# Narrow weight quarters moved from four heads to the last head and the SSD stages

## What was changed

All heads but the last get the plan with 16 narrow quarters. The four units that heads 3, 7, 11 and 14 held besides (z 1, z 2, z 3, mix_ssd 3) go to the last head (z 1), to SSD group 0 (mix_ssd 3, z 2) and to group 1 (z 3). In group 2 the number of narrow quarters stays at 32, with 8 behind its last wide quarter where there were 12; groups 0 and 1 have 16 there (16 and 12 before). The last head and groups 0 to 2 have 32, 48, 48 and 32 narrow quarters (16, 16, 32 and 32 before). The SiLU of z is done by group at the head of each group, where one SiLU over all of z stood in group 0. The stream behind quarter 628 is as it was.

```diff
-G_PLAN_TWO = ("", "", "1111", "111", "111", "111", "111", "NNNNNNNN", "11", "1", "1", "NNNNNNNN", "11", "11", "NNNNNNNN",
-              "11", "11", "NNNNNNNN", "11", "11", "")
-G_SECOND = {3: ("z", 1), 7: ("z", 2), 11: ("z", 3), 14: ("mix_ssd", 3)}
-G_PLAN_LAST = ("W", "W", "W", "W", "NNNN", "W", "W", "W", "W", "NNNN", "W", "W", "WW", "W", "NNNN", "W", "W", "WW",
-               "W", "NNNN", "WW")
+G_PLAN_LAST = ("W", "W", "W", "W", "NNNNNNNN", "W", "W", "W", "W", "NNNNNNNN", "W", "W", "WW", "W", "NNNNNNNN", "W", "W",
+               "WW", "W", "NNNNNNNN", "WW")
 S_PLANS = (
     (),
-    ("WWWW", "WWWW", "WWWW", "WWWW", "WWWW", "NNNNNNNN", "NNNNNNNN", ""),
-    ("WWWWNNNN", "WWWWNNNNNNNN", "WWWWNNNNNNNN", "WWWW", "WWWW", "NNNNNNNN", "NNNN", ""),
-    ("WWWWNNNN", "WWWWNNNNNNNN", "WWWWNNNNNNNN", "WWWW", "WWWW", "NNNNNNNN", "NNNN", ""),
+    ("WWWWNNNNNNNN", "WWWWNNNNNNNN", "WWWWNNNNNNNN", "WWWWNNNNNNNN", "WWWW", "NNNNNNNN", "NNNNNNNN", ""),
+    ("WWWWNNNNNNNN", "WWWWNNNNNNNN", "WWWWNNNNNNNN", "WWWWNNNNNNNN", "WWWW", "NNNNNNNN", "NNNNNNNN", ""),
+    ("WWWWNNNN", "WWWWNNNNNNNN", "WWWWNNNNNNNN", "WWWWNNNN", "WWWW", "NNNNNNNN", "", ""),
     ("NNNN", "NNNN", "NNNN", "NNNN", "NNNNNNNN", "NNNNNNNN", "", ""))
...
-    return G_PLAN_LAST if h == GDN_HEADS - 1 else G_PLAN_TWO if h in G_SECOND else G_PLAN
+    return G_PLAN_LAST if h == GDN_HEADS - 1 else G_PLAN
...
-_narrow = {1: unit("branch_gdn", 0), 2: unit("branch_gdn", 1) + unit("branch_gdn", 2),
-           3: EARLY_QUARTERS[0] + EARLY_QUARTERS[1], 4: unit("branch_gdn", 3) + EARLY_QUARTERS[2]}
+_narrow = {0: unit("z", 0) + unit("z", 1), 1: unit("mix_ssd", 3) + unit("z", 2) + unit("branch_gdn", 0),
+           2: unit("z", 3) + unit("branch_gdn", 1) + unit("branch_gdn", 2), 3: EARLY_QUARTERS[0] + EARLY_QUARTERS[1],
+           4: unit("branch_gdn", 3) + EARLY_QUARTERS[2]}
...
                 A(c_own, cv_c, ACT.Silu).then_inc(K["s_silu"], 1)
+                of_group = slice(XB * g, XB * (g + 1))
+                act.wait_ge(K["narrow_in"], COUNT[UNIT_NO["z", g]])
+                A(z_all[:, of_group, :], z_all[:, of_group, :], ACT.Silu).then_inc(K["silus"], 1)
                 fill(0)
...
-                    act.wait_ge(K["narrow_in"], COUNT[UNIT_NO["z", SSD_GROUPS - 1]])
-                    A(flat(z_all), flat(z_all), ACT.Silu).then_inc(K["silus"], 1)
...
-                dve.wait_ge(K["silus"], 2)
+                dve.wait_ge(K["silus"], g + 2 if g else 1)
```

More of the change, by code:

```diff
@@ L115 @@
     G_STARTS.append(len(QUARTERS))
-    weave(g_plan(_h), unit("k", _h + 1) + unit("v", _h + 1),
-          unit(_kind, _n) + (unit(*G_SECOND[_h]) if _h in G_SECOND else []))
+    weave(g_plan(_h), unit("k", _h + 1) + unit("v", _h + 1), unit(_kind, _n))
 EARLY = []
@@ L130 @@
         _wide += unit("x", XB * _g + _b)
-    weave(S_PLANS[_g] if _g else G_PLAN_LAST, _wide, _narrow[_g] if _g else unit("z", 0))
+    weave(S_PLANS[_g] if _g else G_PLAN_LAST, _wide, _narrow[_g])
 S_STARTS.append(len(QUARTERS))
@@ L1047, in group_s @@
                 fill(3)
-                of_group = slice(XB * g, XB * (g + 1))
                 act.wait_ge(K["y_part"], 4 * g + 1)
@@ L1470, in group_s @@
                     dve.wait_ge(K["o_part"], 2)
-                    dve.wait_ge(K["silus"], 1)
+                    dve.wait_ge(K["silus"], 2)
                     V.tensor_tensor(flat(o_all), flat(o_all), flat(o_gate), ALU.mult).then_inc(K["o_part"], 1)
@@ L1494, in _ @@
                 dve.wait_ge(K["narrow_in"], COUNT[UNIT_NO["branch_ssd", part]])
-                dve.wait_ge(K["silus"], 3)
+                dve.wait_ge(K["silus"], 6)
                 V.tensor_tensor(branch[:, :, ks, :], branch[:, :, ks, :], mix[:, :, ks, :], ALU.mult).then_inc(K["m_part"], 1)
```

## The program it belongs to

```python
def _hybrid_mixer(h, w_in, ...):
    proj = h @ w_in
    z, xbc, dt_raw, qkv, gate, a_raw, b_raw, merge_logits = jnp.split(proj, IN_SPLITS, axis=-1)
    ...
    xbc = jax.nn.silu(_causal_dwconv(front_pad(xbc), ssd_conv_w) + ssd_conv_b) * valid
    ...
    y = _ssd_chunked(xs, dt, A, ...) + ssd_D[:, None] * xs
    y_ssd = _group_rmsnorm(y * jax.nn.silu(z), ssd_norm_w)
    ...
    o = _gated_delta_chunked(q, k, v, g, beta)[:, pad:]
    o = _rmsnorm(o, gdn_norm_w) * jax.nn.silu(gate).reshape(b, l, GDN_HEADS, GDN_DV)
    y_gdn = o.reshape(b, l, GDN_DVW)
    gate_ssd, gate_gdn = jnp.split(merge_logits, N_BRANCH, axis=-1)
    m = jax.nn.sigmoid(gate_ssd) * (y_ssd @ w_branch_ssd) + jax.nn.sigmoid(gate_gdn) * (y_gdn @ w_branch_gdn)
    return m @ w_out
# layer: h += _hybrid_mixer(_rmsnorm(h)); h += _peer(_rmsnorm(h)); then a final norm
```

## Where the time went without the edit

| | before |
|---|---|
| time, median of 3 runs | 1080.95 us (1080.19 to 1082.76) |
| profiled execution: time, span | 1079.62 us, 1077.8 us |
| PE busy | 925.3 us (86%) |
| DVE, ACT, POOL busy | 466.5, 280.2, 160.5 us |
| queue of the weight stream (q1) | 214.46 MB, 61.5% |
| heads 0 to 15 end (copy of a head's output) | 99.9 to 586.6 us |
| product of a group with z, groups 0 to 3 | 628.5 to 747.6 us |

### Profiler output for the unedited kernel

The page is one execution under the profiler, slowest core; times in us unless marked ns, Lnnn a source line. Parts: engine busy times, 40 slices in busy tenths (PEclk is TensorE's granted clock), DMA queues, the critical chain, the costliest instruction groups (busy, mean ns, idle before and its releaser), DMA issues.

```text
span 1077.8 us, 28351 instructions; the slowest of 8 cores (1071.0 to 1077.8 us)
## 1 busy us (share of the span) xinstructions
PE 925.3 (86%) x12365; PEld 617.7 (57%) x12365; DVE 466.5 (43%) x1209; ACT 280.2 (26%) x668; POOL 160.5 (15%) x234
## 2 busy tenths in 40 slices
PE   1889999999999999999999999998677658665665
PEld 0557777777777777777766576768435432222221
DVE  5255554555545545455442343323101455434333
ACT  5333333343333333333310311303101001000001
POOL 0031112222201122222010000000000034332310
PEclk9989999999999999999999999999656665555555
DMA  9977767977799776997776459797999989999997
GB/s 281 343 151 223 233 201 222 308 231 220 223 276 287 217 206 209 323 256 236 252 246 214 123 183 324 242 303 256 340 327 339 325 270 340 343 340 330 342 341 249
DMA packets 69659, 287.55 MB, mean 267 GB/s; under 512 B 7968, under 2 KB 8032, under 8 KB 61216
## 3 DMA queue, kind: packets, MB, share of 16 engines
q1 hardware_dynamic: 58896, 214.46, 61.5%
q0 software_dynamic: 10464, 71.05, 21.6%
q10 hardware_dynamic: 176, 0.23, 0.1%
HBM read 285.34 MB, written 0.36 MB: 265 GB/s over the span
## 4 chain that ended last, share of the span: by engine, by line
PE 65%; DMA 26%; DVE 4%; issue 2%; ACT 2%; SPq 0%; POOL 0%; POOLq 0%; DVEq 0%; ACTq 0%
PE ps_low L445 20%; PE ps_high L445 20%; DMA ring<-up,arena 15%; DMA ring<-w_stream 10%; PE ps_low L499 10%; PE ps_high L452 4%; PE ps_low L452 1%; DMA arena<-const 1%; PE ps_low L827 1%; PE ps_low L527 1%; PE ps_low L601 1%; DVE arena L1369 1%; PE ps_low L608 1%; PE ps_low L639 1%; PE ps_high L820 1%
## 5 line engine op out<-in xcount | busy, mean ns | idle before, releaser
L445 PE MATMUL ps_high<-arena,ring 128*64 128x272 f32 x1728 | 233.1, 398 | 5.3 <-DVE arena L1159 5.3
L499 PE MATMUL ps_low<-ring,arena 128*32 128x128 f32 (+1 forms) x4032 | 189.1, 313 | 34.9 <-DMA ring<-w_stream 30.9
L445 PE MATMUL ps_low<-arena,ring 128*64 128x272 f32 x1664 | 213.0, 400 | 0.0
L499 PEld LDWEIGHTS ps_low<-ring,arena 128*32 128x32 f32 (+1 forms) x4032 | 131.5, 122 | 77.1 <-DMA ring<-w_stream 36.4
L445 PEld LDWEIGHTS ps_high<-arena,ring 128*64 128x64 f32 x1728 | 127.0, 138 | 50.2 <-DVE arena L1159 6.1
L445 PEld LDWEIGHTS ps_low<-arena,ring 128*64 128x64 f32 x1664 | 121.3, 139 | 54.1 <-issue 6.4
L1665 DVE SCALAR_TENSOR_TENSOR arena<-arena,ps_high 128x2048 f32<-128x2048 f32 x32 | 73.2, 2288 | 102.2 <-PE ps_high L820 102.2
L827 PE MATMUL ps_low<-ring,arena 128*32 128x512 f32 x256 | 61.9, 1058 | 55.7 <-DMA ring<-up,arena 45.3
L1207 DVE SCALAR_TENSOR_TENSOR arena<-arena 128x272 f32<-128x272 f32 (+1 forms) x216 | 92.0, 453 | 3.8
L1743 POOL DMA_INDIRECT arena<-down,arena x32 | 30.1, 941 | 403.2 <-DVE arena L1626 317.2
L820 PEld LDWEIGHTS ps_high<-hf_hl,token_of 64*128 64x128 f32 x128 | 37.0, 318 | 64.0 <-issue 38.3
(11 more groups left out here) (271 smaller groups left out, 1049.4 us busy)
## 6 DMA issues: line engine op xcount, KB each, us to landing
ring<-w_stream SPq DMA_DIRECT2D x402, 512.0 KB, 8.6
arena<-gcs_scratch POOLq DMA_DIRECT2D x16, 192.0 KB, 7.3
arena<-xT SPq DMA_DIRECT2D x4, 544.0 KB, 8.7
arena<-const SPq DMA_DIRECT2D x1, 1024.0 KB, 13.9
arena<-gcs_scratch POOLq DMA_DIRECT2D x1, 512.0 KB, 17.3
arena<-down,arena POOLq DMA_INDIRECT x32, 33.0
ring<-up,arena POOLq DMA_INDIRECT x32, 34.2
arena<-xT POOLq DMA_DIRECT2D x1, 256.0 KB, 10.5
```

What stands on the lines that cost most here:

```text
L445: last = mm(out[g, :], lhsT[:, g], rhs, start=start, stop=stop)
L499: last = mm(out[j * width:(j + 1) * width, to:to + cols], tokens, ring[:, half % RING, at:at + cols], start=start, stop=(part == KT - 1 or ...
```

## Measured

The edit saved 0.67% of the run time.

| | before | after |
|---|---|---|
| time, median of 4 runs | 1081.36 us | 1074.48 us |
| ratio to before, 95% interval | | 0.9933 (0.9915 to 0.9951) |
| span of the profiled execution | 1077.8 us | 1071.2 us |
| span of the eight cores | 1071.0 to 1077.8 us | 1064.7 to 1071.2 us |
| PE busy | 925.3 us | 919.8 us |

The kernel is faster by 0.67%, 7.2 us (5.3 to 9.2).

What follows compares the result with a forecast made beforehand. TensorE bounds up to about 735 us, the weight stream behind about 750 us. Stream 3.2 us less against 0.9 us more TensorE work sums to -2.2 us: 1078.7 us predicted, range 1074.5 to 1082.5.

Steps and rivals of the forecast that it cites:

- The move alone pays nothing, 16 narrow quarters cost the same wherever they run: Moving 64 narrow quarters out of four heads gains no TensorE time: 16 cost 3.70 us anywhere, 0.23 each.
- TensorE is busy for 41 to 42 us of every 42, in rich heads or not: Heads: TensorE sets the pace up to about 735 us, busy 41 to 42 us of every 42 us window.
- Gaps in the four heads: Heads losing filler: gaps open by about as much as small stage gaps (0.8 us in 650 to 670) may close.
- The switch to the stream's pace: Behind group 2's last wide quarter, 8 narrow quarters instead of 12: 3.2 us less stream, 0.9 us more TensorE, sum -2.2 us.
- The danger named: SSD groups 0 and 1: at 304 GB/s the ring ends some 7 quarters short, 5.5 us more stream, 1084 us; slower 0.14.
- The SiLU of z by group: SSD groups: the split z SiLU lies on ScalarE, which has room; no time was put on it.
- the wait behind the Square: The one wait near the z SiLU, 1.0 us, is for the Square ahead of it and stays.

Runs made afterwards that it cites:

- the light stream: Kernel before, with transfers issued during heads 3, 7, 11 and 14 bringing only the first of their two quarters, TensorE's instructions unchanged: ratio 0.9963 (0.9946 to 0.9981).
- run 58: Not a follow-up run: the words are "in a torn run 58 records", 58 matmul records of narrow quarters in head 7, kernel before, shown as 1.93 us busy.

## Review

### Why the prediction was wrong

**The main cause was missed.** The largest single part of the 7.2 us is that TensorE no longer pauses in the four rich heads, those that held 32 narrow quarters. With one quarter in two left out of the transfers of these heads, and TensorE's instructions as before, the kernel took 4.0 us less (2.1 to 5.9), and the stretch from the end of head 2 to that of head 14 shrank from 379.0 to 375.7 us, 3.4 us of pauses. A rich head uses 40 quarters, 10.5 MB, in some 34 us; from 180 us on, in head 3, the DMA engines are full (share 0.97 and 313 GB/s from 180 to 190 us on core 4), and they stay so through the ordinary head behind (0.96). Instructions come in blocks of 16 KB over the same engines (98 packets, 1.61 MB on queue 8). In a run of narrow quarters TensorE goes through 64 matmul records and as many weight loads in 1.9 us. A block that comes late then tears the run in the middle of a quarter, at the same instruction on several cores, with 0.67 to 1.23 us listed in head 3. All tears lie on borders of blocks and end 1.0 to 1.6 us behind a block's packet; at one border in head 7 that packet began 4.7 us after the border before it, and 2.6 us with the lighter stream, where TensorE needed the block after 5.9 us. The change takes both ingredients out of the heads: the DMA share from 180 to 190 us is 0.79, and the runs are of 32 records.

**"The move alone pays nothing, 16 narrow quarters cost the same wherever they run" is the step that failed.** It took the price of a dense run without interruption, 3.70 us for 16, for all places. Heads 3, 7 and 11 fell by 4.5, 6.2 and 4.7 us on one core for 16 quarters each, against 4.2 us between the heads of the kernel with the light stream and those of the changed one (33.5 to 29.3). So even without pauses a narrow quarter in a head cost 0.26 us and more: the 64 of them took 17.6 us (375.7 less 358.1). From the end of head 14 to the last wide quarter of SSD group 2, 68 quarters came in for 16.5 us (196.0 to 212.5), 0.24 each, near the 0.23 assumed; 64 of them, in the changed kernel with the old plan of group 2, took 15.5 us. TensorE was to arrive there 0.9 us later and arrived 4.4 us earlier. Of the 5.3 us between, 3.4 are the pauses and about 2 the cheaper place. A wait of 0.6 us for VectorE in the last head, gone behind longer runs of filler, is a piece of these 2 us; the rest is not traced to one place, and no run tries it alone.

**"TensorE is busy for 41 to 42 us of every 42, in rich heads or not" was the reading that hid it.** It rests on one window of the heads, 188 to 230 us, and on that core head 3 ended at 194.5: five sixths of the window are the ordinary head 4 and what follows it. Over the narrow runs of head 7 (299 to 321 us) TensorE was busy for 20.5 of 22 us, and for 21.8 with the light stream. A shorter pause is harder to see: the ends of matmuls are modelled, and in a torn run 58 records that need about 1.7 us showed as 1.93 us busy. The length of a head against its neighbours would have shown it: 35.5 us against 29.2 for 16 quarters more, which at 0.23 us should have been about 33.

**Gaps in the four heads were to open with less filler.** They did not. The waits for VectorE between 170 and 540 us are 2.8 us in 12 pieces on every core before and after. What closed are the pauses for instructions: seven of the eight cores list none there after the change, and the eighth one of 0.6 us.

**The switch to the stream's pace was right, and its size too.** Eight instead of 12 narrow quarters behind the last wide one of group 2 were to give 2.2 us net. Put alone into the kernel before, they gave 2.8 us (1.6 to 3.9). This and the lighter stream in the rich heads together, with no quarter moved out of a head, gave 6.4 us (4.1 to 8.8) of the 7.2. The forecast held this part alone, and so it came out at 2.2 us for 7.2.

**The danger named did not come.** Groups 0 and 1 with 68 quarters each were to leave the ring short if the stream ran at 304 GB/s. It ran at 0.98 to 1.00 share and 304 to 337 GB/s there, and TensorE of the slowest core listed no wait for a transfer before 750 us. From 600 to 728 us only that core listed a pause for instructions, of 0.2 us, though the engines are as full as in the rich heads. Here most of TensorE's time is wide matmuls, four quarters and 64 records in 7.5 us, so that an instruction block lasts longer: 7 to 12 us between block packets, where the two borders in head 7 are 5.9 us apart. That this is why no pause came is argued from these numbers; no run tries it.

**The SiLU of z by group** was to lie beside the path, and nothing in the trace speaks against it: the wait behind the Square is 0.9 us after 1.0. In group 3, TensorE now waits 1.1 us for ScalarE at the SiLU of C, where it waited 0.2 us, near the time at which the stream becomes the limit. It was not tried alone. After the change the first four waits of TensorE from 587 to 780 us read:

```profile
PE ps_low L497 <- DMA ring<-w_stream: 7.8, 13, 1.4
PE ps_high L497 <- issue: 1.8, 1, 1.8
PE ps_low L722 <- ACT arena L1026: 1.1, 1, 1.1
PE ps_high L735 <- ACT arena L1040: 0.9, 1, 0.9
```

The second row is the same kind of pause in group 3, where only narrow quarters are left, at 746.6 us, and it is the larger prize left: on all eight cores, before and after the change, TensorE stops at record 10583, the border of a block, for 1.6 to 3.8 us from one record to the next. Whether the end would come sooner without it is not shown, as the stream sets the pace soon behind it.

The Trainium skill ("Runtime: NRT & Kernel Launch", Instruction fetch mechanics) says that a sequencer fetches its instructions in 16 KiB blocks over a DMA queue of its own while it runs the current ones, and that the cost is mostly hidden. On the blocks this trace agrees: 1.61 MB in 98 packets is 16.4 KB each. On hidden it agrees for the ordinary heads, and not for the rich ones, where 3.4 us showed.

The Trainium skill ("DMA: Bandwidth & Descriptors", Queues, rings and completion order) says that an engine takes turns between its queues and finishes a packet before it switches, which would make an instruction block wait behind weight traffic. The later start of the block's packet under the full stream, 4.7 us after the border for 2.6, is what such waiting would give. No run here shows that order itself.

### What to carry to other kernels

When a stretch runs short matmuls while the DMA engines are full, compare its length with that of a like stretch at a lower DMA share before pricing what is moved out of it: busy time shows the difference only in part. And look where a window lies before calling it that of a stage: with a ring of 32 quarters the DMA engines are busiest behind the stretch that empties it. Put the quarters that bring most bytes per TensorE time beside long matmuls, so that the stream fills the engines where instructions are consumed slowly. And keep few byte-heavy pieces behind the last piece at which TensorE sets the pace: each one that stands ahead of it is loaded in time that DMA would have idled away.

### What the runs showed of the hardware that was not expected

- Pauses of 0.2 to 2.1 us inside runs of TensorE matmuls that wait for no semaphore, at a DMA share of 0.96 over the narrow runs of head 7, gone at 0.75 with the same instructions (heads 3, 7, 11: 33.8 to 35.5 us on core 4, then 33.5 us).
- The pauses lie only on borders of TensorE's instruction blocks, 126 matmul records apart, and end 1.0 to 1.6 us behind the packet of a block (0.9 to 1.6 in group 3). Under the full stream that packet begins 4.7 us after the border before, with the lighter one 2.6 us (head 7).
- The same full engines (share 0.98 to 1.00) with next to no such pause (0.2 us on one core) where wide matmuls, 7.5 us for 64 records, make up most of the work.
- Part of a pause is booked as busy TensorE time: 1.5 us of "issue" listed on a core that lost 2.9 us.
